# A two-layer diffusion-transformer kernel: four conditioning calls of each layer moved into the DeltaNet scan, and a new order of work at segment ends

**Profiler page.** One profiled execution on the slowest core, in us unless ns is written; L12 is line 12 of the kernel. 1 busy time (PEld: TensorE's weight loads), 2 busy tenths in 40 slices (PEclk: granted clock), 3 DMA queues, 4 the chain that ended last, 5 costly groups with the idle time before them and its releaser, 6 DMA issues.

```text
span 3872.0 us, 79743 instructions
## 1 busy us (share of the span) xinstructions
PE 3632.9 (94%) x34326; PEld 3040.6 (79%) x34326; DVE 1907.7 (49%) x3404; ACT 1102.5 (28%) x2541; POOL 1172.2 (30%) x997
## 2 busy tenths in 40 slices
PE   6999999889899999999997999999898999999997
PEld 4778888777788888888885778888677778888886
DVE  4455556555555333333347365556455554444446
ACT  3454234344322111111114454242344231111112
POOL 1431100145304333333322331200354143434432
PEclk8999999889899999999998999999899999999999
DMA  4240000100101010101011220000100111111111
GB/s 186 88 166 33 32 23 12 55 4 4 62 12 44 33 44 32 43 32 43 32 53 55 83 115 12 23 23 23 40 4 4 56 44 55 44 44 54 43 54 55
DMA packets 30696, 180.49 MB, mean 47 GB/s; under 512 B 2624, under 2 KB 8256, under 8 KB 15168
## 3 DMA queue, kind: packets, MB, share of 16 engines
q1 hardware_dynamic: 29104, 173.53, 12.1%
q10 hardware_dynamic: 1296, 2.61, 0.2%
HBM read 167.74 MB, written 8.39 MB: 45 GB/s over the span
## 4 chain that ended last, share of the span: by engine, by line
PE 82%; DVE 8%; ACT 4%; issue 2%; POOL 1%; DMA 1%; PEld 1%; ACTq 0%; PEldq 0%; DVEq 0%; POOLq 0%; SPq 0%
PE ps L1525 40%; PE ps L867 10%; PE ps L877 7%; PE ps L900 4%; PE ps L1003 3%; PE ps L1045 2%; PE ps L1336 2%; PE ps L1345 1%; PE ps L1310 1%; PE ps L909 1%; PE ps L1088 1%; PE ps L1373 1%; PE ps L1406 1%; PE ps L1110 1%; DVE Yn L2576 1%
## 5 line engine op out<-in xcount | busy, mean ns | idle before, releaser
L1525 PE MATMUL ps<-Yn_parts,ring_parts 128*128 128x512 f32 (+1 forms) x3888 | 801.2, 367 | 2.2 <-DVE Yn_parts L2843 1.9
L1525 PEld LDWEIGHTS ps<-Yn_parts,ring_parts 128*128 128x128 f32 x3888 | 672.2, 189 | 129.1 <-DVE Yn_parts L2843 5.2
L1525 PE MATMUL ps<-temp_parts,ring_parts 128*128 128x512 f32 (+1 forms) x2560 | 729.3, 371 | 5.3 <-DVE Hn_parts L2790 3.6
L3150 POOL TENSOR_TENSOR ring_parts<-ring,consts 128x2048 fp32r<-128x2048 f32 x62 | 286.4, 4619 | 1092.5 <-DMA ring<-in_ff 1092.5
L1525 PEld LDWEIGHTS ps<-temp_parts,ring_parts 128*128 128x128 f32 x2560 | 462.3, 188 | 93.2 <-issue 5.3
L2736 DVE SCALAR_TENSOR_TENSOR Xn<-ps,mods,Xn 128x256 f32<-128x256 f32 (+1 forms) x364 | 251.6, 691 | 559.4 <-PE ps L1525 501.8
L867 PE MATMUL ps<-ring_parts,Xn_parts 128*128 128x256 f32 x2560 | 505.5, 293 | 15.3 <-DVE Hn_parts L2320 12.1
L1525 PE MATMUL ps<-Hn_parts,ring_parts 128*128 128x512 f32 (+1 forms) x1280 | 469.7, 367 | 0.0
L2123 ACT ACTIVATE Yn<-ps 128x256 f32<-128x256 f32 (+1 forms) x160 | 88.5, 553 | 1240.1 <-PE ps L1525 1240.1
L867 PEld LDWEIGHTS ps<-ring_parts,Xn_parts 128*128 128x128 f32 x2560 | 418.3, 196 | 17.0 <-issue 12.3
L2842 DVE TENSOR_TENSOR Yn<-Yn 128x256 f32<-128x256 f32 (+1 forms) x160 | 179.5, 1122 | 404.7 <-ACT Yn_parts L2125 404.7
(11 more groups left out here) (356 smaller groups left out, 5469.3 us busy)
## 6 DMA issues: line engine op xcount, KB each, us to landing
ring<-in_ff SPq DMA_DIRECT2D x64, 1024.0 KB, 4.7
ring<-in_ada SPq DMA_DIRECT2D x22, 2048.0 KB, 8.7
ring<-in_halves SPq DMA_DIRECT2D x26, 1024.0 KB, 4.8
Xn<-in_x SPq DMA_DIRECT2D x2, 2560.0 KB, 11.0
Hn<-in_ada SPq DMA_DIRECT2D x2, 2048.0 KB, 20.7
Xn<-in_x SPq DMA_DIRECT2D x2, 2048.0 KB, 19.3
kept_x<-Xn SPq DMA_DIRECT2D x4, 1024.0 KB, 4.4
Xn<-kept_x SPq DMA_DIRECT2D x2, 2048.0 KB, 9.1
```

What stands on the lines that cost most here:

```text
L1525: m = pe.matmul(ps[:, bank, 0:hi - lo], w[a][:, k, j * P:(j + 1) * P], x[b][:, k, lo:hi], start=(k == 0 and part == 0), stop=(k == k_n - 1 ...
L3150: link(TT(by(half_hi[s]), by(half[s]), spread(ones, 1, HALF // P), ALU.mult))
```

**Starting point.**

| what | value |
|---|---|
| time, median of 3 runs | 3865.11 us (3864.84 to 3870.62) |
| profiled execution: time, span | 3873.81 us, 3872.0 us |
| busy over the span: TensorE, VectorE, ScalarE, GpSimd | 3632.9, 1907.7, 1102.5, 1172.2 us |
| latent attention of layer 0, 222 to 357 us: TensorE busy | 126.80 of 135.00 us |
| most of the scan of layer 0, 780 to 1034 us: TensorE busy | 226.74 of 254.00 us |
| the filler product of the scan there (`rope_row` in "seed", L1318) | 18 records, 8.2 us busy |
| the join on the chain of waits | about 2062 to 2096 us |
| the end on the chain of waits | about 3824 to 3872 us |

**Computes.**

```python
def reference(...):
    silu_c, silu_cc = jax.nn.silu(c), jax.nn.silu(c_ctx)
    for layer in range(DEPTH):
        sh1, sc1, g1, sh2, sc2, g2 = split(silu_c @ ada_w[layer] + ada_b[layer])       # the same for ctx with silu_cc
        y, yc = token_mixers(x * (1 + sc1) + sh1, xc * (1 + csc1) + csh1, ...)         # window attention, gated DeltaNet,
                                                                                       # retention, latent attention
        x = layer_norm(ALPHA * x + g1 * (y @ w_out[layer]), ln1_g[layer], ln1_b[layer])
        x = layer_norm(ALPHA * x + g2 * (relu((x * (1 + sc2) + sh2) @ w1) ** 2 @ w2), ln2_g[layer], ln2_b[layer])
        ...                                                                            # xc alike in the first layer
    return x
```

**Change tried.** Calls 2 to 5 of each layer leave latent attention. In the scan each of eight steps works on one chunk: its product ("rows") behind step "b", in the place of the filler product, then, a step later, its copy from PSUM by ScalarE ("keep") and the turn of the copy ("turn"); after every second turn VectorE adds the bias ("cond"). Chunks come into a part of `Xn`, in eight pieces of 256 KB, each loaded when the one before it has landed; what is loaded back into that part of `Xn` waits for the last turn. Behind the output projection the first MLP products wait for the lower half of a split segment alone, with the wait for its other half at their fifth step. At the join and at the end, inverse, scaling, modulation and split stand in another order, and the modulation of the first segment and part of the scaling stand before the evacuation of the last products.

```diff
-ADA_WITH = [[(0, 2), (0, 3), (0, 4), (0, 5), (1, 0), (1, 1)], [(1, 2), (1, 3), (1, 4), (1, 5)]]
+ADA_WITH = [[(1, 0), (1, 1)], []]
+ADA_SCAN = (2, 3, 4, 5)
+ADA_RING = 4 + 2 * sum(len(calls) for calls in ADA_WITH)
 PREP_HALVES, OUT_HALVES = 11, 4
...
+        scan_chunk = Xn[:, 0:KT * CW].rearrange("p (k n) -> p k n", k=KT)
+        scan_kept = Xn[:, KT * CW:KT * CW + 2 * CW].rearrange("p (a n) -> p a n", a=2)
+        assert KT * CW + 2 * CW <= KT // 2 * NTOK
+        def rows_before(L, j):
+            return ADA_RING + 2 * len(ADA_SCAN) * L + j
...
+            def on_step(what, s_):
+                return [(what, s_, 0, s_ - 1)] if 1 <= s_ <= 2 * len(ADA_SCAN) else []
+            def conds(s_):
+                return [("cond", s_, 0, c) for c in range(len(ADA_SCAN)) if s_ == 2 * c + 2]
...
                 plan += y(1) + late("x1", 0) + late("x1", 1) + soon("qkd", 0) + soon("mask", 0)
-                plan += u(1) + late("off", 0) + late("off", 1) + soon("pk", 0)
+                plan += u(1) + on_step("keep", s_) + late("off", 0) + late("off", 1) + soon("pk", 0)
                 plan += y(2) + late("x2", 0) + soon("gsum", 1) + late("x2", 1) + soon("atm", 0)
...
                 plan += y(4) + soon("qkd", 1) + late("acc", 0) + late("acc", 1) + one("reach", s_, 0)
-                plan += u(4) + soon("pk", 1) + one("reach", s_, 1) + soon("atm", 1)
+                plan += [u(4)[0]] + on_step("turn", s_) + [u(4)[1]] + conds(s_) + soon("pk", 1) + one("reach", s_, 1) + soon("atm", 1)
                 if s_ == NT - 1:
...
                 plan += [("a", s_, 0, 0)] + both("wide", s_) + soon("start", 0) + then("gsum", 0)
-                plan += [("b", s_, 0, 0)] + soon("seed", 0) + soon("start", 1) + soon("mask", 1) + soon("seed", 1)
+                plan += [("b", s_, 0, 0)] + on_step("rows", s_ + 1) + soon("seed", 0) + soon("start", 1) + soon("mask", 1) + soon("seed", 1)
                 plan += part("arg", s_ + 2, 0) + then("exp", 0) + then("gram", 0) + part("at", s_ + 2, 0)
...
                 load(mine[PREP_HALVES])
+                for j in range(2 * len(ADA_SCAN)):
+                    if j:
+                        sp.wait_ge(sems["ada_rows"], rows_before(L, j))
+                    for k in range(KT):
+                        piece = KT * (rows_before(L, j) - ADA_RING) + k
+                        if k:
+                            sp.wait_ge(sems["ada_in"], 16 * piece)
+                        sp.dma_start(scan_chunk[:, k, :], d["ada"][rows_before(L, j)].rearrange("p (k n) -> p k n", k=KT)[:, k, :]).then_inc(sems["ada_in"], 16)
+                sp.wait_ge(sems["ada_mm"], rows_before(L + 1, 0) // 2)
                 if L:
...
                         m.then_inc(sems[f"u_pk{q}"], tally(f"u_pk{q}"))
-                    if what == "seed" and s_ and q == 0:
+                    if what == "rows":
+                        pe.wait_ge(sems["ada_in"], 16 * KT * (rows_before(L, lv + 1) - ADA_RING))
+                        for k in range(KT):
+                            g = 32 * (k % 4)
+                            for bank, at_col, c0, c1 in ((0, P, 0, CW - P), (1, P, CW - P, CW)):
+                                m = pe.matmul(ps[g:g + 32, bank, at_col:at_col + c1 - c0], silu_c[:, 2 * k:2 * k + 32], scan_chunk[:, k, c0:c1],
+                                              start=(k < 4), stop=(k >= 4), skip_group_check=True)
+                        m.then_inc(sems["ada_rows"], 1)
+                    if what == "turn":
+                        pe.wait_ge(sems["ada_kept"], rows_before(L, lv + 1))
+                        pe.wait_ge(sems["u_ysb1"], nth("u_ysb1", 4 * s_ + 4))
+                        for j in range(4):
+                            at_col = 2 * P + 2 * (4 * (lv % 2) + j)
+                            m = pe.matmul(ps[:, 3, at_col:at_col + 2], scan_kept[:, lv % 2, j * P:(j + 1) * P], cst["pick"],
+                                          start=True, stop=True, skip_group_check=True)
+                        if lv % 2:
+                            m.then_inc(sems["ada_mm"], 1)
+                    if what == "seed" and s_ == NT - 1 and q == 0:
                         pe.matmul(ps[:, 0, P:512], ident, rope_row[:, 0:512 - P], start=(q == 0), stop=True, skip_group_check=True)
...
                         pe.wait_ge(sems["u_inv0"], nth("u_inv0", 2 * s_ + 1))
+                        if s_:
+                            pe.wait_ge(sems["ada_sum"], rows_before(L, min(2 * len(ADA_SCAN), s_ - s_ % 2)) // 2)
                         for q_ in range(2):
...
                          4 if last == 2 else 2: {0: lambda: settle_var(L, last), 6 if last == 2 else 4: lambda: settle_wide(L, last)}}
+                for c in range(len(cols)):
+                    first_use = [of[0] for of in order].index(c)
+                    assert 4 not in hooks.setdefault(first_use, {})
+                    hooks[first_use][4] = lambda c=c: pe.wait_ge(sems["h_split"], nth("h_split", 2 * c + 2))
                 for n_, (c, s, j) in enumerate(order):
-                    pe.wait_ge(sems["h_split"], nth("h_split", c + 1))
+                    pe.wait_ge(sems["h_split"], nth("h_split", 2 * c + 1))
                     pe.wait_ge(sems["split"], nth("split", 1 if s == ready_first(L) else 2))
...
                         hooks[(5, *ends[c])] = {0: lambda: end_part(L, 0), 2: lambda: end_var(L, 0)}
-                        hooks[(7, *ends[c])] = {1: lambda: end_part(L, 1), 3: lambda: end_var(L, 1)}
+                        hooks[(7, *ends[c])] = {0: lambda: end_wide(L, 0), 1: lambda: end_part(L, 1), 3: lambda: end_var(L, 1)}
                 for n_, (j, lo, hi) in enumerate(down_order(L)):
...
                     end_mean(L, 2)
-                    end_wide(L, 0)
                     end_wide(L, 1)
...
-            def modulate_high(L, c):
+            def modulate_high(L, c, between=lambda: None):
...
                 which = 1 if lo < NCTX else 0
-                act.wait_ge(sems["h_seg"], nth("h_seg", c + 1))
-                for k in range(4 if L and c else KT):
-                    if L and c and k == 0:
+                beside = L and c
+                for k in range(4 if beside else KT):
+                    if k == 4:
+                        between()
+                    if k % 4 == 0:
+                        act.wait_ge(sems["h_seg"], nth("h_seg", 2 * c + 2 if beside else 2 * c + k // 4 + 1))
+                    if beside and k == 0:
                         act.wait_ge(sems[f"x_part_{2 * (c - 1)}"], x_saved(2 * (c - 1)))
-                    if L and c == 2 and k == 3:
-                        act.wait_ge(sems["h_high"], nth("h_high", 2 * len(tokens(L - 1)) + 2 * c))
+                    if beside and k == 3:
+                        act.wait_ge(sems["h_high"], nth("h_high", 2 * len(tokens(L - 1)) + 2 * c + 1))
                     m = A(G_hi[:, k, lo:hi], X[:, k, lo:hi], ACT.Identity, bias=mod[:, SH1 + k, which:which + 1],
...
                         A(b["vn"][have], ps[have, 4 + q, 0:256], ACT.Copy, scale=-1.0).then_inc(sems[f"u_x1{q}"], tally(f"u_x1{q}"))
+                    if what == "keep":
+                        act.wait_ge(sems["ada_rows"], rows_before(L, lv + 1))
+                        A(scan_kept[:, lv % 2, 0:CW - P], ps[:, 0, P:CW], ACT.Copy)
+                        A(scan_kept[:, lv % 2, CW - P:CW], ps[:, 1, P:2 * P], ACT.Copy).then_inc(sems["ada_kept"], 1)
                     if what == "gz":
...
                     root(1)
+                    affine(0)
                     square(2)
                     root(2)
-                    affine(0)
                     affine(1)
...
                     return
-                act.dma_start(params[:], d["params"][L + 1]).then_inc(sems["params_in"], 16)
+                act.dma_start(params[:], d["params"][L + 1]).then_inc(sems["consts_in"], 16)
                 small_weights(L + 1)
...
                 affine(0)
-                root(1)
-                modulate_high(L + 1, 0)
+                keep(1)
+                modulate_high(L + 1, 0, lambda: root_kept(1))
                 affine(1)
-                act.wait_ge(sems["params_in"], 16)
+                act.wait_ge(sems["consts_in"], 80)
                 mla_item(0)
...
                     dve.wait_ge(sems[f"x_part_{c}"], 16)
-                for k in range(KT):
-                    if L and k % 4 == 0:
-                        dve.wait_ge(sems["ln_out"], 2 * c + k // 4 + 1)
-                    m = TS(Hm[:, k, lo:hi], X[:, k, lo:hi], mod[:, SC1 + k, which:which + 1], mod[:, SH1 + k, which:which + 1], ALU.mult, ALU.add)
-                link(m)
-                dve.sem_inc(sems["h_seg"], tally("h_seg"))
-            def modulate_low(c):
+                for b in halves_of(L, c):
+                    if L:
+                        dve.wait_ge(sems["ln_out"], 2 * c + b + 1)
+                    for k in range(4 * b, 4 * b + 4):
```

(82 more changed lines are left out.)

**Outcome.** Slower: a run takes 0.89% more time than it did.

The kernel became slower: 3907.18 us median (3888.74 to 3913.55, 7 runs) against 3869.24 us (3850.72 to 3875.29, 7 runs), ratio 1.0089 with a 95% interval of 1.0070 to 1.0107. The profiled execution of after took 3889.42 us, near the low end, with a span of 3887.6 us; against the profiled span of before it shows 15.6 us of the loss.

The account below looks back on a forecast made before the run. TensorE was taken to bound both stages, latent attention (busy 126.80 of 135 us) more than the scan. Sum: 3865 - 42 (latent attention) + 28 (scan) - 12 (segment ends) = 3839 us; predicted 3840 us, between 3803 and 3878.

Parts of the forecast that it names:

- Latent attention: Latent attention: eight conditioning calls leave, 6 us of TensorE each, 48 us at most; 42 us counted as won.
- the 6 us taken off for waits: Latent attention: a few waits that the leaving calls cover come out, so 42 us are counted, not 48.
- Segment ends: Join, end and both MLP starts: modulation and scaling go ahead, the wait is halved; 12 us won.
- Work put into the scan: Scan, 16 steps: product perhaps 0.5 us, turn 0.95 us, ScalarE copies some 0.3 us each step; about 28 us given back.
- a gap of the step: Scan, behind step "b": 2.36 us in which TensorE has only filler and seeds, so the product mostly fits.
- The loads: Scan: eight pieces of a chunk loaded one after another, 2.8 us each, 22.4 us of a 23.5 us step.
- the strongest way to slower: Scan: at 4 us a piece every step waits some 8 us, 128 us in all, about 3967 us; any slowdown over 0.2%: 0.17.

**Why the prediction was wrong.**

The main cause of the measured loss is the loading of a 2 MB chunk in every scan step. With the seven later loads of each layer left out, and all the other work of the change kept, the kernel took 3851.61 us, 0.9948 (0.9929 to 0.9967) of before; with them it is 1.0089 (1.0070 to 1.0107). The difference, 1.4% or some 55 us, is more than the whole loss. Over the two scans, from the first to the last of the products named "gsum", the profiled executions differ by 50.1 us (482.1 us with the loads, 432.0 us without). Of these, 32.2 us are waits of TensorE for a chunk, and 16.2 us are longer busy time of TensorE in the same 12,896 matmul records, at a granted clock of 0.87 and 0.88 instead of 0.92 and 0.93.

Point by point:

- Latent attention: the forecast was that eight calls of 6 us of TensorE leave and 42 us are won. The two traces show 42.4 us. This was right; that it came so close is partly luck, since the 6 us taken off for waits were not worked out.
- Segment ends: 12 us were forecast. The new order alone took 0.9977 (0.9961 to 0.9993) of the time before, about 9 us, and the traces show 9.6 us: 4.0 at the join, 2.2 at the second MLP start, 3.4 at the end, and nothing at the first MLP start. Right in kind, a little large.
- Work put into the scan: 28 us were forecast for product, turn and copies, on the ground that the product mostly fits into a gap of the step. Without the later loads the two scans grew by 21.4 us, in single executions, between which a scan that nothing had changed differed by 8.1 us. Between the "gsum" products TensorE was then busy 27.2 us longer (397.4 against 370.2 us) while the stretches grew by 14.5 us, so about half of the added work went into time in which it had stood still. The size and the gap were about right; what product, turn and copies cost each was not measured apart.
- The loads: this is the step that failed. The sum had no term for them. A late chunk was named as the strongest way to slower, with a chance of 0.17 for all ways to slower together: eight landings of 2.8 us are 22.4 us, just inside a step of 23.5 us. Two things were left out. The 2.8 us were the median of another load. The median of the new pieces is 2.8 us too, but in a row they were issued 3.2 us apart on average (2.6 to 5.8 us). And there is one buffer, so the next load cannot start before the product has read the last chunk. One step of the new kernel, among the longest, measured 2.0 us of product and 29.0 us of landings, 31.1 us in all. TensorE waited 32.2 us for chunks in nine of sixteen steps. In such a wait of 6.4 us its clock went down (granted clock 1.00 before, 0.52 in the wait, 0.50 behind it), and the product after it took 3.7 us instead of 2.0 us. Together the scans grew by 67.6 us in the traces, against 28 us in the forecast.

The obvious story, that the loss goes once the landings no longer stand in a row, fell too. With all pieces of a chunk issued at once TensorE never waited for one, and the kernel took 1.0135 (1.0082 to 1.0187); with one load of 2 MB it took 1.0171 (1.0145 to 1.0197). There TensorE stood still for up to 3.1 and 3.7 us inside groups of matmuls, with no semaphore behind it, while the load ran (284 GB/s over the 5 us around one such gap); the clock then fell to 1.2 GHz, with all pieces at once for 207 us of the two scans in all, against 75 us before the change and 65 us without the later loads. Loading piece by piece keeps those gaps shorter (at most 1.3 us and 2.1 us in the two scans) and pays with late chunks instead.

That TensorE lacks instructions in these gaps is what the DMA records of the traces point to, though no run slows the loading of instructions alone. The gaps mostly stop TensorE inside a group of alike matmuls, the profile finds no releaser, and the long ones are gone where the loads are. The Trainium skill (Runtime: NRT & Kernel Launch, section "Instruction fetch mechanics") says that an engine's instructions are brought by DMA in blocks of 16 KiB. The kernel before moves 0.80 MB in 49 packets on its instruction queue in 211 us of the scan, 16.3 KB each, which agrees. The eight traces have 94 such gaps of more than 1 us; 93 of them end 1.2 to 1.6 us after one of these packets has landed, and one ends 0.96 us after it. A moment taken at random in the first scan of the kernel before lies so behind a landing in one case of ten. In the two scans of the kernel before, all six of these packets had landed when the gap began; with one load of 2 MB none of the fourteen had. The packets themselves took no longer (at most 1.47 us in both), so they came late; what held them back is not shown.

The profiled executions show 15.6 us of a loss that is about 34 us by the ratio (0.0089 of 3869 us). The seven runs after the change lie between 3889 us at a mean clock of 0.959 and 3914 us at 0.951, so the longer runs are those with the lower clock; where in the kernel they lost it, no trace shows.

**What to carry to other kernels.**

Work moved into a stage with idle DMA still has to be fed there: with a single buffer, refilled only after it is read, a step cannot be shorter than load plus use (29.0 and 2.0 us in one step here), and the median time of one load elsewhere is not the spacing of eight loads in a row. Where TensorE runs thousands of small matmuls, a large load next to them can cost more than it hides, by gaps that have no releaser and by the lower clock behind them. So look at the granted clock and at the waits named "issue" of the stage that receives the work, not only at its idle time.

**What the runs showed of the hardware.**

Two things were not expected. First, gaps of TensorE without any releaser grew between the "gsum" products of the two scans from at most 1.2 us to 3.1 us (eight pieces at once) and 3.7 us (one load of 2 MB) when loads ran beside the scan, and went back to at most 1.2 us when they did not. Nearly all end 1.2 to 1.6 us after a 16 KB packet of the instruction queue has landed, as told above.

Second, such gaps can cost far more than themselves. With eight pieces at once, a gap of 1.2 us at 873.3 us was followed by a clock of 0.50 from 878 to 883 us. That kernel has 132 us more at 1.2 GHz than the kernel before, while its TensorE gaps in the first scan are no longer in sum (23.3 us against 25.1 us). Against the kernel without the later loads, which has the same work, TensorE stood still 8.1 us longer over both scans and was busy 52.2 us longer. Not every gap does this: in the kernel before, one of 1.2 us at 837.5 us was followed by 10 us at a clock of 1.00, and which gap lowers the clock stays open. Loads alone do not lower it where TensorE has no pause: in the output projection and MLP of the kernel before the clock is 1.00 from 1060 to 2050 us, beside loads of 1 MB, for example here (columns: stretch, its length, busy time of PE, PEld, DVE, ACT, POOL with counts, granted clock, DMA share, GB/s):

```profile
1445.00:1450.00 5.00, 5.00 (x28) 4.31 (x27) 2.53 (x4) 1.01 (x2) 0.34 (x1) 1.00 0.57 210
```
